# Seven-product FFN units: three shared k-tile pairs instead of two, in rings of four and five slots

### What does this kernel compute?

```python
D_MODEL, SEQ = 2048, 256
D_FF = 5632

def rms_norm(x, g):
    return (x * lax.rsqrt(jnp.mean(x * x, axis=-1, keepdims=True) + EPS)) * g

def swiglu(x, w_gate, w_up, w_down):
    return (jax.nn.silu(x @ w_gate) * (x @ w_up)) @ w_down

h = x + 0.5 * swiglu(rms_norm(x, ffn1_norm), ffn1_w_gate, ffn1_w_up, ffn1_w_down)
u = rms_norm(h, mix_norm)
# forgetting attention and gated linear attention on u @ w_in, merged by gates, @ w_out
h = h + merged @ w_out
h = h + 0.5 * swiglu(rms_norm(h, ffn2_norm), ffn2_w_gate, ffn2_w_up, ffn2_w_down)
h = h + sigmoid(rms_norm(h, ple_norm) @ w_ple_gate) * (p @ w_ple_proj)
out = rms_norm(h, final_norm)
```

### What does the change do?

Three units instead of two are shared (US), the rings of high parts have four quads (QUADS), and one ring of five slots (TALL) holds raw parts, over which the low parts are written in place; its slots are free once multiplied, not once split. The three A units stand side by side ahead of a stage's last unit, the three B units come first in the next stage, and copy_parts and combine stand behind the first B unit instead of at the end of the stage. The third shared unit's later products lie in two pieces, so their split is two instructions on ScalarE and two on VectorE. The masks of the attention move into the same bytes (corner), and GpSimd makes them after down1a. The wait of the loads of up2a for the end of the phase before is replaced by waits for each slot. make_sums and split_sums go unit by unit.

```diff
-US = 2
-QUADS = 3
+US = 3
+QUADS = 4
+TALL = 5
     own = [("S", pair, u) for u in range(UNITS)]
     if pair > first:
-        own = [("B", pair, 0), own[US], ("B", pair, 1), *own[US + 1:]]
+        own = [("B", pair, u) for u in range(US)] + own[US:]
     if pair + 1 < pairs:
-        later = [("A", pair + 1, u) for u in range(US)]
-        own = [*own[:-2], *later, *own[-2:]]
+        own = [*own[:-1], *[("A", pair + 1, u) for u in range(US)], own[-1]]
...
-        quad_free, raw_free, trio_free = [b0 - 2, b0, early], [b0 - 2, b0, early], [early] * US
-        order, quad, slot, at, made = ((0, 1, 2) if name == "up2a" else (2, 0, 1)), 0, 0, b0, []
+        kinds = [kind for p in range(first, pairs) for kind, _, _ in stage_of(p, first, pairs)]
+        quads = [(i - len(kinds)) % QUADS for i in range(len(kinds))]
+        whole = UNITS * (pairs - first)
+        slots = [(r - whole) % TALL for r in range(whole)]
+        if name == "up2a":
+            quads[0], slots[0:2] = 0, (0, 1)
+        quad_free, trio_free = [b0 - 2, b0, early, early], [early] * US
+        raw_free, raw_split = [0, 0, b0 - 2, b0, early], [b0 - 2, b0, 0, 0, 0]
...
+        def tall(name, q, split):
+
+            if q < 2:
+                return tiles_in((raw, raw_r)[split])[:, 4 * q:4 * q + 4, :]
+            if q < 4:
+                return tiles_in((lo_raw, w_lo)[split])[:, 4 * q - 8:4 * q - 4, :]
+            return more(name)[split][:, 0:4, :]
+
+        def later_tiles(name, u, split):
+
+            if u == 0:
+                return (more(name)[split][:, 12:15, :],)
+            if u == 1:
+                return ((room, room_r)[split][:, 8:11, :],)
+            return (corner, corner_r)[split].rearrange("p (a c) -> p a c", a=2), more(name)[split][:, 15:16, :]
...
-                if up == "up2a":
-                    sp.wait_ge(multiplied, BLOCK[up])
...
-                        if it.kind != "B" and it.raw_free > 0:
-                            sp.wait_ge(lo_split, it.raw_free)
+                        if it.kind != "B":
+                            if it.raw_split > 0:
+                                sp.wait_ge(lo_split, it.raw_split)
+                            if it.raw_free > 0:
+                                sp.wait_ge(multiplied, it.raw_free)
...
-                            sp.wait_ge(lo_split, it.trio_free)
-                            sp.dma_start(trio(up, it.unit)[:, 0:2, :], source[:, 2:4, :]).then_inc(trio_full[it.unit], 16)
+                            sp.wait_ge(multiplied, it.trio_free)
+                            sp.dma_start(later_tiles(up, it.unit, 0)[0][:, 0:2, :], source[:, 2:4, :])\
+                              .then_inc(trio_full[it.unit], 16)
...
                     for k, it in enumerate(stage):
                         split_item(name, it)
+                        if k == 0 and n > 0:
+                            copy_parts(name, pair)
                         if k == 1 and pair > 0:
...
                             silu(stage[0].at, name, pair - 1)
...
-                    if pair + 1 < pairs:
-                        copy_parts(name, pair + 1)
...
+                        if k == 0 and n > 0:
+                            combine(name, pair)
                         if k == 1 and pair > 0:
                             hidden_out(name, pair - 1)
...
-                    if pair + 1 < pairs:
-                        combine(name, pair + 1)
```

More of the change, by code:

```diff
@@ L49 @@
 UNITS = KD // BK
-US = 2
-QUADS = 3
+US = 3
+QUADS = 4
+TALL = 5
 DOWN_OF = {"up1a": "down1a", "up1b": "down1b", "up2a": "down2a", "up2b": "down2b"}
 BEFORE = {"up1a": "up1a", "up1b": "down1a", "up2a": "up2a", "up2b": "down2a"}
-Item = namedtuple("Item", "kind pair unit at quad quad_free raw raw_free raw_count trio_free trio_count step")
+Item = namedtuple("Item", "kind pair unit at quad quad_free raw raw_free raw_split raw_count trio_free trio_count step")
 def stage_of(pair, first, pairs):
@@ L108, in item_tables @@
 def item_tables(block):
-    counts, steps, stages, after = {"raw": [0] * QUADS, "trio": [0] * US}, 0, {}, {}
+    counts, steps, stages, after = {"raw": [0] * TALL, "trio": [0] * US}, 0, {}, {}
     for name, (pairs, first) in UPS.items():
@@ L113, in item_tables @@
         early = block[BEFORE[name]]
-        quad_free, raw_free, trio_free = [b0 - 2, b0, early], [b0 - 2, b0, early], [early] * US
-        order, quad, slot, at, made = ((0, 1, 2) if name == "up2a" else (2, 0, 1)), 0, 0, b0, []
+        kinds = [kind for p in range(first, pairs) for kind, _, _ in stage_of(p, first, pairs)]
[6 more added lines that the diff above has]
+        raw_free, raw_split = [0, 0, b0 - 2, b0, early], [b0 - 2, b0, 0, 0, 0]
+        slot, at, made = 0, b0, []
         for p in range(first, pairs):
@@ L118, in item_tables @@
             for kind, pair, u in stage_of(p, first, pairs):
-                q = order[quad % QUADS]
-                quad += 1
-                raw, r_free, r_count, t_free, t_count, step = None, 0, 0, 0, 0, 0
+                q = quads[at - b0]
+                raw, r_free, r_split, r_count, t_free, t_count, step = None, 0, 0, 0, 0, 0, 0
                 if kind != "B":
-                    raw = order[slot % QUADS]
+                    raw = slots[slot]
                     slot += 1
                     counts["raw"][raw] += 1
-                    r_free, r_count = raw_free[raw], counts["raw"][raw]
-                    raw_free[raw] = at + 1
+                    r_free, r_split, r_count = raw_free[raw], raw_split[raw], counts["raw"][raw]
+                    raw_free[raw], raw_split[raw] = at + 1, 0
                 if kind == "A":
@@ L133, in item_tables @@
                     trio_free[u] = at + 1
-                stage.append(Item(kind, pair, u, at, q, quad_free[q], raw, r_free, r_count, t_free, t_count, step))
+                stage.append(Item(kind, pair, u, at, q, quad_free[q], raw, r_free, r_split, r_count, t_free, t_count, step))
                 quad_free[q] = at + 1
@@ L138, in item_tables @@
         stages[name] = made
-        after[block[DOWN_OF[name]]] = (raw_free, quad_free)
+        split_after = [max(quad_free[n], raw_free[2 + n]) for n in range(2)]
+        after[block[DOWN_OF[name]]] = (raw_free[0:2], split_after)
     return stages, after
@@ L156, in filled @@
         return n // RING + 1
-    def raw_after(blk):
-        first = blk - blk % RING
-        return AFTER[first][0][blk % RING // 2] if first in AFTER else blk - RING + 1
     def split_after(blk):
@@ L209, in build @@
                                             ("more1", [P, 16, COLS], F32), ("more1_r", [P, 16, COLS], F32R))
-        room, room_r = shared(("room", [P, 9, COLS], F32), ("room_r", [P, 9, COLS], F32R))
-        raw = sb("raw", [P, RING, BK, COLS])
-        w_hi, w_lo = sb("w_hi", [P, RING, BK, COLS], F32R), sb("w_lo", [P, RING, BK, COLS], F32R)
+        room, room_r = shared(("room", [P, 11, COLS], F32), ("room_r", [P, 11, COLS], F32R))
+        corner, corner_r = shared(("corner", [P, 2 * COLS], F32), ("corner_r", [P, 2 * COLS], F32R))
+        raw, raw_r = shared(("raw", [P, RING, BK, COLS], F32), ("raw_r", [P, RING, BK, COLS], F32R))
+        w_lo, lo_raw = shared(("w_lo", [P, RING, BK, COLS], F32R), ("lo_raw", [P, RING, BK, COLS], F32))
+        w_hi = sb("w_hi", [P, RING, BK, COLS], F32R)
         scratch = sb("scratch", [P, TT, COLS])
         ident = sb("ident", [P, P])
[L215 to L218, removed]
+        causal, up_to = corner[:, 0:3 * P], corner[:, 3 * P:4 * P]
+        later_in_chunk, ones, thin_rows = corner[:, 4 * P:5 * P], corner[:, 5 * P:6 * P], corner[:, 6 * P:8 * P]
         in_chunk = sb("in_chunk", [P, 2])
@@ L231, in build @@
         forget_bias = sb("forget_bias", [P, HEADS])
-        thin_rows = sb("thin_rows", [P, TOK])
         thin_z = sb("thin_z", [P, TT, 2 * THIN_FOX])
@@ L244, in build, with tiles_in @@
         gla_sumsq, gla_meansq, gla_rstd = sb("gla_sumsq", [P, 2]), sb("gla_meansq", [P, 2]), sb("gla_rstd", [P, 2])
-        raw_tiles = raw[:, :, :, :].rearrange("p r b c -> p (r b) c")
-        hi_tiles = w_hi[:, :, :, :].rearrange("p r b c -> p (r b) c")
-        lo_tiles = w_lo[:, :, :, :].rearrange("p r b c -> p (r b) c")
+        def tiles_in(ring):
+            return ring[:, :, :, :].rearrange("p r b c -> p (r b) c")
         def more(name):
             return (more1, more1_r) if name in ("up1a", "up1b") else (more2, more2_r)
-        def raw_quad(name, q):
-            return raw_tiles[:, 4 * q:4 * q + 4, :] if q < 2 else more(name)[0][:, 0:4, :]
@@ L256, in hi_quad @@
         def hi_quad(name, q):
[L257 to L269, removed]
@@ L270, in build @@
-        m1_copy, m5_copy = room[:, 7, :], room[:, 8, :]
+            return tiles_in(w_hi)[:, 4 * q:4 * q + 4, :] if q < 2 else more(name)[1][:, 4 * q - 4:4 * q, :]
+        def tall(name, q, split):
[10 more added lines that the diff above has]
```

(135 more changed lines are left out.)

### What did one profiled run look like?

The page is one execution under the profiler, slowest core; times in us unless marked ns, Lnnn a source line. Parts: engine busy times, 40 slices in busy tenths (PEclk is TensorE's granted clock), DMA queues, the critical chain, the costliest instruction groups (busy, mean ns, idle before and its releaser), DMA issues.

```text
span 2247.1 us, 24310 instructions
## 1 busy us (share of the span) xinstructions
PE 2217.0 (99%) x9950; PEld 1827.4 (81%) x9950; DVE 1337.5 (60%) x1318; ACT 1050.7 (47%) x1147; POOL 40.4 (2%) x71
## 2 busy tenths in 40 slices
PE   8999999999999999999999998899999999999998
PEld 7888888888888888877778887788878888888886
DVE  5777544677555444445655654777754467755555
ACT  6445434454444444464444443454543345544454
POOL 0000000000010000010000000000000000000000
PEclk9999999999999999999999999999999999999999
DMA  8455456555465666665655664555546664556654
GB/s 312 177 202 205 164 196 205 207 186 191 175 201 187 198 195 190 175 179 173 174 168 159 187 187 143 213 172 203 207 149 191 204 221 171 197 178 212 187 189 147
DMA packets 161079, 425.66 MB, mean 189 GB/s; under 512 B 11320, under 2 KB 11328, under 8 KB 143568
## 3 DMA queue, kind: packets, MB, share of 16 engines
q1 hardware_dynamic: 159216, 419.21, 57.3%
q0 software_dynamic: 1472, 4.70, 0.8%
q10 hardware_dynamic: 288, 0.30, 0.0%
HBM read 422.06 MB, written 2.11 MB: 189 GB/s over the span
## 4 chain that ended last, share of the span: by engine, by line
PE 97%; DMA 1%; DVE 1%; ACT 0%; issue 0%; ACTq 0%; POOLq 0%; POOL 0%
PE acc L1470 18%; PE acc L1472 18%; PE acc L1471 18%; PE acc L1513 6%; PE acc L1515 6%; PE acc L1514 6%; PE turn L1515 4%; PE turn L1513 4%; PE turn L1514 4%; PE fox L1515 4%; PE fox L1514 4%; PE fox L1513 4%; DMA raw<-in_ffn_up 1%; PE turn L1490 1%; PE acc L1507 0%; PE turn L1762 0%
## 5 line engine op out<-in xcount | busy, mean ns | idle before, releaser
L1003 DVE TENSOR_TENSOR w_lo<-raw,w_hi 128x1024 fp32r<-128x1024 f32 x451 | 557.9, 1240 | 604.0 <-ACT w_hi L573 603.6
L573 ACT ACTIVATE w_hi<-raw 128x1024 fp32r<-128x1024 f32 x451 | 477.0, 1060 | 704.0 <-PE acc L1472 633.9
L1470 PE MATMUL acc<-w_hi,x_both 128*128 128x512 f32 x940 | 370.7, 394 | 2.8 <-DVE x_both L1165 2.8
L1472 PE MATMUL acc<-w_hi,x_both 128*128 128x512 f32 x940 | 366.3, 390 | 0.0
L1471 PE MATMUL acc<-w_lo,x_both 128*128 128x512 f32 x940 | 365.9, 389 | 0.0
L1470 PE MATMUL acc<-w_hi,slab_r 128*128 128x512 f32 x832 | 325.9, 392 | 2.6 <-DVE w_lo L1003 2.6
L1472 PE MATMUL acc<-w_hi,slab_r 128*128 128x512 f32 x832 | 324.5, 390 | 0.0
L1471 PE MATMUL acc<-w_lo,slab_r 128*128 128x512 f32 x832 | 324.4, 390 | 0.0
L1058 DVE TENSOR_TENSOR w_lo<-raw,w_hi 128x2048 fp32r<-128x2048 f32 x84 | 192.2, 2290 | 100.8 <-ACT w_hi L629 100.3
L629 ACT ACTIVATE w_hi<-raw 128x2048 fp32r<-128x2048 f32 x84 | 161.2, 1919 | 191.1 <-PE fox L1515 93.5
L1470 PEld LDWEIGHTS acc<-w_hi,x_both 128*128 128x128 f32 x940 | 176.5, 188 | 44.8 <-issue 5.7
(11 more groups left out here) (368 smaller groups left out, 3200.9 us busy)
## 6 DMA issues: line engine op xcount, KB each, us to landing
raw<-in_ffn_up SPq DMA_DIRECT2D x88, 1024.0 KB, 4.9
raw<-in_ffn_w_down SPq DMA_DIRECT2D x176, 512.0 KB
raw<-in_w_in SPq DMA_DIRECT2D x96, 512.0 KB
more<-in_ffn_up SPq DMA_DIRECT2D x46, 1024.0 KB, 4.9
raw<-in_w_merge_gate SPq DMA_DIRECT2D x64, 512.0 KB
raw<-in_ffn_up SPq DMA_DIRECT2D x37, 512.0 KB, 4.0
raw<-in_w_out SPq DMA_DIRECT2D x32, 512.0 KB
raw<-in_w_ple_gate SPq DMA_DIRECT2D x32, 512.0 KB
```

Source lines behind the costliest of these rows:

```text
L573: nc.scalar.activation(w_hi[:, slot, :, :], raw[:, slot, :, :], ACT.Copy).then_inc(hi_split, 1)
L1003: nc.vector.tensor_tensor(w_lo[:, slot, :, :], raw[:, slot, :, :], w_hi[:, slot, :, :].bitcast(F32), ALU.subtract).then_inc(lo_split, 1)
L1470: nc.tensor.matmul(to, hi(kt)[:, tok], w_hi[:, slot, k, :], start=kt == 0, stop=False)
L1472: last = nc.tensor.matmul(to, lo(kt)[:, tok], w_hi[:, slot, k, :], start=False, stop=kt == BK * nb - 1)
```

### How long did it take before?

| what | value |
|---|---|
| time, median of 3 | 2249.02 us |
| profiled execution: its own time, its span | 2249.12 us, 2247.1 us |
| PE busy | 2217.0 us (99%), 9950 matmuls |
| DVE busy | 1337.5 us (60%), 1318 instructions |
| ACT busy | 1050.7 us (47%), 1147 instructions |
| DMA | 425.66 MB, mean 189 GB/s |
| granted clock, whole span | 0.995 |
| granted clock, 1400 to 1410 us and 1410 to 1420 us | 0.70, 0.78 |
| granted clock, 1660 to 1680 us | 0.93 |

### What was predicted before the run?

TensorE was taken as the bound, with VectorE and ScalarE only having to be in time. 2249 - 11.6 (matmuls) - 15 (waits gone) + 20 (new waits) = 2242.5 us; predicted 2243 us, range 2229 to 2258 us.

### Faster or slower?

Run time stayed within half a per cent, down by 0.36%.

| | before | after |
|---|---|---|
| time, median of 8 runs | 2249.39 us (2248.64 to 2249.89) | 2241.80 us (2239.93 to 2242.27) |
| ratio, 95% interval | | 0.9964 (0.9954 to 0.9975) |
| profiled execution: span | 2247.1 us | 2240.4 us |
| PE busy, matmuls | 2217.0 us, 9950 | 2209.0 us, 9899 |
| DVE busy | 1337.5 us (60%) | 1417.1 us (63%) |

A forecast was written before the change was run, and what follows sets the result against it.

The forecast's parts named there:

- A third shared unit saves 51 matmuls of 0.227 us, 11.6 us: In each of 17 pairs, one product of three TensorE matmuls goes: 11.6 us gained.
- The waits at the start and end of up2a go, taken as 15 us: TensorE's waits of 9.3 and 3.0 us starting up2a and 2.6 us starting down2a: 15 us taken as gone.
- the last unit's place in the ring caused the 2.6 us wait: At down2a's start: up2a's last unit no longer sits in the quad the first down block needs; within the 15 us.
- The third later unit's split stands behind the silu, 1.2 us in each of 17 pairs, 20 us: At a pair's start: operands needed after 4.1 us, ready at about 5.1; wait and refill lose 20 us in all.
- The combination of the seven products has 5.4 us and costs nothing: Behind the last shared product: combination took 4.3 us, now has 5.4 us; nothing added to the time.
- The way to the other side: At pair boundaries: lower clock or late combination and loads, 2.2 us lost per pair, about 2260 us; slower by over 0.2%: 0.23.

### Why was the prediction right, and where its terms were off?

The prediction was 2243 us, 2229 to 2258; measured were 2241.8 us. It was a sum of two gains and one loss. A few names, so that the points can be read alone: up1a, up1b, up2a and up2b are the phases of the up product of the two feed-forward parts, down2a is the down phase behind up2a, a pair is a pair of column tiles, and the later units are the shared ones that open a pair. The sum, point by point:

**A third shared unit saves 51 matmuls of 0.227 us, 11.6 us.** Right. With the silu moved behind the third later unit's split, three shared units took 2218.79 us and two took 2229.84 us, 11.0 us apart; in each of three up phases 12 matmuls less were 2.72 us less.

**The waits at the start and end of up2a go, taken as 15 us.** The load wait's part was right in mechanism; the term was too small: 18.9 us. With two shared units, the new rings and no late split, and so with the matmul count of the kernel before, the three stretches around up2a took 18.9 us less in the trace. The term was made of waits alone (9.3, 3.0 and 2.6 us). The granted clock of 0.70 and 0.78 was read there, but the half-rate matmuls got no term, and no reason was given for leaving them out: before, the 14 matmuls behind the 9.3 us wait started every 0.427 us instead of 0.227, about 3 us, and down2a was 1.7 us longer behind the 2.6 us wait. Against that 1.1 us of the 3.0 us wait stayed. The wait ahead of the loads did most of it, 11 to 12 us: put back into the changed kernel, it makes 2252.8 us, 11.0 us more and slower than the kernel before; taken from the first two loads of the old kernel, with nothing else changed, it makes 2238.2 us, 11.6 us less. The rest, the end of up2a and the shorter second wait, was not taken apart: both waits stayed when the load wait alone was moved, and both changed with the rings and the order of the units together. That the last unit's place in the ring caused the 2.6 us wait, as the prediction has it, is argued and not shown.

**The third later unit's split stands behind the silu, 1.2 us in each of 17 pairs, 20 us.** Right in mechanism, a little small: 23.0 us. Sixteen pairs lost the forecast 1.2 us (0.91 us of idle time, and the matmul behind it came another 0.3 us late), and moving the silu, with VectorE's product that follows it, behind that one split took the kernel from 2241.8 to 2218.8 us. One pair lost 3.7 us, some 2.5 us by the wait and the rest by the clock, and that was not foreseen. It is the second stage of up2a, the first with a silu there: a table load of ScalarE stands ahead of the silu and starts only behind the pair's start at 1456.99, the wait was 2.24 us, and from about 1464.4 to 1467.8 the matmuls ran at half rate:

```profile
1457.22 1.28 ACT L632 ACT_TABLE_LOAD   x1 [3.01 <-issue]
...
1458.52 1.57 ACT L632 ACTIVATE scratch<-acc,rstd 128x256 f32<-128x256 f32 x4
...
1463.47 0.50 PE L1531 MATMUL turn<-more_r,y_r 128*128 128x512 f32 x1 [2.24 <-DVE more_r L1076]
...
1464.62 0.63 PE L1532 MATMUL fox<-corner_r,room_r 128*128 128x512 f32 x1
1465.04 0.63 PE L1533 MATMUL fox<-more_r,room_r 128*128 128x512 f32 x1
```

**The combination of the seven products has 5.4 us and costs nothing.** Right. In the trace of the changed kernel it ended 1.4 us ahead of a pair's start (498.13 against 499.49), and no wait of TensorE is put down to it.

**The way to the other side (the short waits also lower the clock, or combination and loads come late, 2260 us).** It did not come. The granted clock stayed at 1.00 through the sixteen waits of 0.91 us; only the 2.24 us wait had a fall behind it. Nor was a load late at a pair's start: with the split ahead of the silu, no wait was left there.

So the two misses, 3.9 us of gain and 3.0 us of loss too little, nearly cancelled, and that the forecast came within 1.2 us is owed to this. (The prediction's own numbers make 2242.4 us, and 17 times 1.2 us is 20.4 us and not 20; neither matters.) With the measured sizes -11.6 - 18.9 + 23.0 is -7.5, and -7.6 us were measured. An agreement to 0.1 us is chance: by the medians of the runs the same three steps are -11.0, -20.0 and +23.0 us, which makes -8.0. The main cause of the outcome is not the third shared unit as built. That unit saved 11.6 us of matmuls and lost 23.0 us by standing third behind a silu; the kernel got faster because the start and end of up2a gave 18.9 us, most of it by one load wait.

The Trainium skill, page "ScalarE: Activation LUTs", section "What ACT_TABLE_LOAD costs", gives 1283 ns for the load and a drain of 1380 ns more. The load agrees with the 1.28 us above. A drain adds nothing here: the load starts 0.23 us after the pair's start, where the silu of another pair starts 0.20 us after it, the silu starts 0.02 us behind the load, and the wait is longer than the others by 1.33 us (2.24 - 0.91), the load's length.

### What carries over to other kernels?

Where TensorE has no gap, price a saved product at its matmuls, and then go through the order of the helper engines at each stage border: an operation that can start only at the border (here the silu) delays every split behind it, and it matters as soon as the units ahead of that split get shorter than the delay. Order such work behind the splits whose inputs are there already. When a change has several parts, time the smallest one alone: a wait moved past two loads of the old kernel brought 11.6 us, where the new scheme with its rings and that wait gone brought 8.0 us.

### What did the runs show of the hardware?

In these traces a wait cost more than its idle time in two ways. Behind each wait of 0.91 us the next matmuls came 1.2 us late. And in some cases the granted clock fell to half (1.2 GHz) during or behind the wait. The windows of the kernel before right after its 9.3 us wait show it (stretch, its length, then busy time and instructions of PE, PEld, DVE, ACT and POOL, granted clock, DMA share, GB/s):

```profile
1408.00:1412.00 4.00, 3.89 (x9) 3.12 (x10) 3.45 (x4) 1.56 (x5) 0.00 (x0) 0.50 0.75 240
1412.00:1414.00 2.00, 2.00 (x6) 1.52 (x6) 0.00 (x0) 0.00 (x0) 0.00 (x0) 0.50 0.93 238
1414.00:1416.00 2.00, 2.00 (x10) 1.60 (x9) 0.00 (x0) 0.00 (x0) 0.00 (x0) 0.92 0.80 336
```

The starts of the matmuls are 0.427 us apart there and 0.227 us at the full 2.4 GHz. Falls came with waits of 9.3, 2.6 and 2.24 us; no row shows one behind the sixteen waits of 0.91 us or the one of 1.07 us. The length of the wait alone does not decide it. With the load wait put back into the changed kernel, the same wait of 2.24 us had a clock of 1.00 behind it. The wait of 3.0 us in the kernel before had 1.00 behind it too (1426 to 1430 us), and with the load wait moved behind two loads the same wait had 0.64 around its end. The Trainium skill, page "TensorE: Matmul & The Clock Gate", section "What's actually happening", names the same two states, 1.2 and 2.4 GHz, and its section "Wait — 56ns, not 53.3ns?" gives 426.7 ns for 512 columns at the lower and 215.7 ns at the full clock. The first agrees with 0.427 us; at the full clock these float32r matmuls take 0.227 us, and the measurement decides.

VectorE at 68 of 80 us busy, in strict order with ScalarE and TensorE, did not hold up a single matmul in the stretch from 440 to 520 us once the silu stood behind the split. A busy share of 85% on a helper engine was no sign of a bottleneck here.
